# GLA heads of a hybrid decoder step: six half blocks of modulation in pairs beside three of the six tiles

## The chip, the core and the metric

The kernel runs on one core of one Trainium2 chip. The metric is device time in microseconds (us) of one execution. Below, TensorE (PE) multiplies matrices, VectorE (DVE) and ScalarE (ACT) work on whole tiles, GpSimd (POOL) issues some of the DMAs and does a little arithmetic, and SyncE (SP) issues most of the DMAs, in the order in which they are written.

## What is computed

One step of a decoder layer with 512 prompt tokens and 8 x 4 sampled tokens, width 2048, all in float32. Cut to what matters here:

```python
mod = jnp.dot(jax.nn.silu(c), w_ada[l]) + b_ada[l]              # 9 rows of c, 6 x 2048 columns
sh1, sc1, g1, sh2, sc2, g2 = jnp.split(mod[:, None, :], N_MOD, axis=-1)
h = rmsnorm(x, g_mix[l]) * (1 + sc1) + sh1
z = jnp.dot(h, w_in[l])
zq, zk, zv, zu, gq, gk, gv, gg, ga = jnp.split(z, split_idx, axis=-1)
# windowed attention of zq, zk, zv -> o_a; pooling mixer of zu -> o_b
log_a = jax.nn.log_sigmoid(jnp.dot(ga, w_a2[l]) + b_a2[l]) / GLA_GATE_TAU
o_c, S = gla_mixer(gq, gk, gv, log_a, S0)                       # 4 heads, keys 128, values 256, chunks of 32
o_c = rmsnorm(o_c, g_gla[l]) * jax.nn.silu(gg)
x = x + g1 * jnp.dot(concat([o_a, o_b, o_c]), w_out[l])
h2 = rmsnorm(x, g_ffn[l]) * (1 + sc2) + sh2
gate, up = jnp.split(jnp.dot(h2, w_gu[l]), 2, axis=-1)
x = x + g2 * jnp.dot(jax.nn.silu(gate) * up, w_down[l])         # then a last rmsnorm
```

The modulation `mod` has 12288 columns. sh1 and sc1 are needed at the start; the rest (g1, sh2, sc2, g2) only after the heads, so it is worked out piece by piece beside the input projection.

## The kernel before

**Stages.** Eight whole blocks of 512 columns of the modulation come first (0 to about 135 us). Then the input projection runs tile by tile: k, v, q0 to q3, ga, four tiles of the pooling input, and four GLA heads of six tiles each (gq, gk, gv0, gv1, gg0, gg1; about 330 to 771 us). Then follow the output projection and the FFN, to the end.

**A tile** is 128 columns of w_in. TensorE runs k = 0 to 15 over the 2048 rows, six matmuls for each k (L1951 and after; the weights are split in a high and a low part, three products for each of two halves of the tokens). The weights of a tile come as two loads of 512 KB into RW, are split by ScalarE (`hi`, WH) and VectorE (`lo`, WL) three loads ahead, and the result, in one of two pairs of banks of PJ, is copied out by ScalarE (`evacuate`), which counts in `freed`. `project` takes a table of side jobs: after k it runs the jobs noted for k.

**A half block** is 256 columns of the remaining modulation: step b, numbered through, 32 in all. `ada_half` (L1907) runs 64 matmuls over four slots AR0 to AR3, 512 KB each, 16 per slot in groups of four, and counts `ada_used` after each slot (on the profile, L1913). Its result lies in the pair of banks of PJ that the tile does not use, so it first waits until the tile before has been evacuated (`freed`). ScalarE copies the rows to ADAR (`rows`, L874, counts `ada_rows`), `turn_rows` (L1917; on the profile L1925) turns them by four matmuls into the second bank of the pair, and VectorE adds the bias into MOD (`mod_part`, L1291, counts `mod_done`). A tile does not begin before the `mod_done` of all steps before its own.

**Beside each tile of a head** stands one half block. `beside` (L2236) names the tile, the k after which the half runs, the k after which it is turned, and the head's own jobs: o_turn (the head before, beside gq at k = 4), gates and pool_group (beside gk), k_by_token and inside (beside gv0), v_turn(0) (gv1), v_turn(1), dec_outs and six pairs of chunks (gg0), two pairs, block_out and four seq_pairs (gg1). dec_outs writes into the bank pair of the half block, and does not wait for `freed` itself, since the half before it did.

**Orders written out by hand.** ScalarE and VectorE run through the same heads, each in one order: `hi(v + LEAD)`, the head's steps, `head_rows` (ScalarE) or `head_mod` (VectorE), `hi(v + (1 + LEAD))`, and so on. SyncE issues all weight loads in one queue: at loop step t it issues `load(t + RAW)`, which waits until the weights of t are used, and at the first half of each tile ahead of it `load_half(x)` (L599), the eight transfers of 256 KB for the next half block; each of its slots waits until the half block before has used that slot. So a half's load runs from one half block to the next. GpSimd writes a head's state out at its end (SS, SD), and reads HP and the next head's SD (1 MB) when the head's output has been mixed (`mixed`, by VectorE after o_turn).

Of the kernel before, what the change touches and what calls it, by code (L numbers as in the profile page):

```python
# [141 lines left out]


def hb_in_head(h, name):

    return A_FIRST + 8 + len(HEAD_TILES) * h + HEAD_TILES.index(name)

# [106 lines left out]
def program(nc, ctx, ins, outs):  # L254
# [317 lines left out]
    def _(sp):  # L572
# [39 lines left out]
        for t in range(T_OUT):  # L612
            if t >= T_W["q0"] and t % 2 == 0 and t != T_W["ga"]:
                x += 1
                if x < N_HB:
                    load_half(x)
            load(At(t + RAW))
# [232 lines left out]
    def _(a):  # L850
# [141 lines left out]
        for h in range(GH):  # L992
            def head_rows(name):
                rows(hb_in_head(h, name), (at(h, name)[0] + 1).mod(2))

# [10 lines left out]
            head_rows("gq")  # L1006
            hi(v + (1 + LEAD))
            a.wait_ge(S["att_stored"], NB)
            a.wait_ge(S["kv_out"], 16 * 6)
# [3 lines left out]
            hi(v + LEAD)  # L1013
            head_rows("gk")
            a.wait_ge(S["pool_mm"], h + 1)
# [22 lines left out]
            head_rows("gv0")  # L1038
            hi(v + (1 + LEAD))
            evacuate(m, v + 1, GV[0][:, :])  # L1040

# [3 lines left out]
            head_rows("gv1")  # L1045
            hi(v + (1 + LEAD))
            evacuate(m, v + 1, GV[1][:, :])

# [4 lines left out]
            a.activation(OTD[:, :], dec_out(m), ACT.Copy).then_inc(S["out_sq"], 1)  # L1053
            head_rows("gg0")
            hi(v + (1 + LEAD))
# [12 lines left out]
            a.activation(VR[:, 1, :], VR[:, 0, :], ACT.Sqrt, bias=eps, scale=1.0 / DV).then_inc(S["norm_rms"], 1)  # L1068
            head_rows("gg1")
            hi(v + (1 + LEAD))  # L1070
# [204 lines left out]
    def _(d):  # L1275
# [195 lines left out]
        for h in range(GH):  # L1471
            def head_mod(name):
                mod_part(hb_in_head(h, name), (at(h, name)[0] + 1).mod(2))

# [15 lines left out]
            if h:  # L1490
                mix_head(h - 1)
            lo(v + (1 + LEAD))
            head_mod("gq")

# [22 lines left out]
                .then_inc(S["to_last"], 1)  # L1517
            head_mod("gk")
            d.wait_ge(S["exp_b"], h + 1)
# [18 lines left out]
            d.tensor_tensor(GK[:, :], GK[:, :], EN[:, :], ALU.mult).then_inc(S["k_decayed"], 1)  # L1538
            lo(v + LEAD)
            lo(v + (1 + LEAD))  # L1540
            d.wait_ge(S["k_decayed"], h + 1)
# [3 lines left out]
            for n in range(2):  # L1545
# [6 lines left out]
                .then_inc(S["a_masked"], 1)  # L1552
            head_mod("gv0")

            v = at(h, "gv1")[1]
            lo(v + LEAD)
            lo(v + (1 + LEAD))
            head_mod("gv1")

            v = at(h, "gg0")[1]  # L1560
            lo(v + LEAD)
            for c in range(12):
                if c == 4:
                    lo(v + (1 + LEAD))
                if c == 8:
                    head_mod("gg0")
                update(c)
# [16 lines left out]
            for b in range(2, 4):  # L1584
                seq_update(b)
            head_mod("gg1")
            d.wait_ge(S["norm_rms"], h + 1)
# [299 lines left out]
    def _(e):  # L1887
# [41 lines left out]
        def ada_beside(m, b, k_half, k_turn):  # L1929
# [6 lines left out]
            return {k_half: [half], k_turn: [lambda: turn_rows(b, (m + 1).mod(2))]}  # L1936

        def joined(*sides):
            out = {}
            for s in sides:  # L1940
                for k, jobs in s.items():
                    out.setdefault(k, []).extend(jobs)
            return out
# [191 lines left out]
        for h in range(GH):  # L2135
# [75 lines left out]
            def dec_outs():  # L2211

                out = dec_out(at(h, "gg0")[0])
                e.wait_ge(S["state_in"], 16 * (h + 1))
                e.wait_ge(S["q_by_seq"], h + 1)
                for n in range(3):
                    for j in range(4):
                        x, y = (ATD[:, 2 * DEC_T * j:2 * DEC_T * j + 32], GVT[:, NB, :]) if n == 2 else \
                            (QDM[:, 4 * n + j, :], SD[:, 2 * j + n, :])
                        mm = e.matmul(out[32 * j:32 * j + 32, :], x, y, start=(n == 0), stop=(n == 2),  # L2220
                                      skip_group_check=True)
                mm.then_inc(S["dec_out_mm"], 1)
# [12 lines left out]

            def beside(name, k_half, k_turn, *sides):  # L2236
                b = hb_in_head(h, name)
                m, v = at(h, name)
                project(m, v, joined(*sides, ada_beside(m, b, k_half, k_turn)), b)

            beside("gq", 6, 11, {4: [lambda: o_turn(h - 1)]} if h else {})
            beside("gk", 4, 10, {2: [gates], 5: [pool_group]})
            beside("gv0", 6, 12, {4: [k_by_token], 9: [inside]})
            beside("gv1", 6, 11, {4: [lambda: v_turn(0)]})
            def chunks_of(k, n):
                jobs = [lambda: pair_up(n)]
                return {k: [lambda: block_out(n // 2 - 1)] + jobs if n and n % 2 == 0 else jobs}

            beside("gg0", 4, 10, {3: [lambda: v_turn(1)], 6: [dec_outs]}, *[chunks_of(5 + 2 * n, n) for n in range(6)])
            beside("gg1", 5, 10, chunks_of(1, 6), chunks_of(3, 7), {5: [lambda: block_out(NB - 1)]},  # L2250
                   {k: [lambda n=n: seq_pair(n)] for n, k in enumerate((7, 9, 12, 14))})
# [290 lines left out]
```

## Time and profile before

| | us |
|---|---|
| three timed runs | 2430.22, 2431.30, 2428.72; median 2430.22 |
| the profiled execution | 2430.17 |
| its span, first to last instruction | 2428.0 |
| TensorE busy (matmuls) | 2319.4 (96% of the span) |
| VectorE, ScalarE, GpSimd busy | 1551.2, 922.2, 238.6 |

A line of the profile names the source line, the engine, the operation and the tiles as out<-in. A busy TensorE is not one at its peak. What matters is the chain of work that ended last: the span followed back from the last instruction, at each step to what released it. A piece of another engine or of a DMA on that chain is time in which TensorE waited. "issue" on it is time for which the profile shows no cause.

### The profile page before, as it was taken

How to read it: one execution, taken by the hardware profiler on the slowest of the kernel's cores; microseconds unless marked ns; L12 is line 12 of the kernel's file. 1: busy time of each engine (PE TensorE's matmuls, PEld its weight loads, DVE VectorE, ACT ScalarE, POOL GpSimd, SP SyncE). 2: the span in 40 equal slices, each digit the busy share in tenths (PEclk: the TensorE clock that was granted, in tenths of full speed). 3: DMA queues.
4: the chain of work that ended last, by engine and by line, in shares of the span. 5: the costliest groups of instructions: out<-in, count | busy, mean ns of one | idle time of the engine just before them, and what ended most of it. 6: DMA issues, size and time to landing. Idle time of an engine off the chain costs nothing.

```text
span 2428.0 us, 44374 instructions
## 1 busy us (share of the span) xinstructions
PE 2319.4 (96%) x18645; PEld 2172.0 (89%) x18645; DVE 1551.2 (64%) x2240; ACT 922.2 (38%) x1328; POOL 238.6 (10%) x289
## 2 busy tenths in 40 slices
PE   5679999999999999899999999999999989999996
PEld 1179888888897999899999999999999989999996
DVE  0442642333335223787887888788778778888898
ACT  2122442423234222654444444444444433333443
POOL 3150140000000111100000000000000211011131
PEclk9889999999999999999999999999999999999998
DMA  9956455656563433223443443344344676365552
GB/s 336 332 177 210 155 155 191 217 169 214 176 227 107 172 114 103 109 103 137 169 153 119 159 156 128 137 169 161 118 162 154 259 262 228 133 216 189 181 215 89
DMA packets 191079, 422.43 MB, mean 174 GB/s; under 512 B 14693, under 2 KB 116885, under 8 KB 188833
## 3 DMA queue, kind: packets, MB, share of 16 engines
q1 hardware_dynamic: 171072, 341.35, 40.8%
q0 software_dynamic: 17216, 73.78, 8.7%
q10 hardware_dynamic: 2592, 4.46, 0.5%
q8 instruction: 148, 2.42, 0.4%
q14 instruction: 51, 0.41, 0.0%
HBM read 365.45 MB, written 54.08 MB: 173 GB/s over the span
## 4 chain that ended last, share of the span: by engine, by line
PE 91%; DMA 3%; DVE 2%; issue 2%; ACT 1%; POOL 0%; SPq 0%; DVEq 0%; POOLq 0%; ACTq 0%
PE PJ L2339 28%; PE PS L2339 28%; PE PJ L1960 25%; DMA AR<-in_weights 3%; PE PJ L1913 2%; PE PJ L1903 1%; PE PJ L2304 1%; PE PS L2195 1%; PE PJ L1925 1%; PE PJ L2281 1%; DVE HS L1802 0%; PE PS L2304 0%; DVE X L1880 0%; PE PS L2233 0%; PE PS L2198 0%
## 5 line engine op out<-in xcount | busy, mean ns | idle before, releaser
L2339 PE MATMUL PS<-HS,WO 128*128 128x272 f32 x5376 | 687.0, 289 | 10.5 <-issue 9.8
L2339 PEld LDWEIGHTS PS<-HS,WO 128*128 128x128 f32 x5376 | 682.0, 189 | 12.0 <-issue 12.0
L2339 PE MATMUL PJ<-HS,WO 128*128 128x272 f32 x5376 | 683.6, 289 | 0.0
L2339 PEld LDWEIGHTS PJ<-HS,WO 128*128 128x128 f32 x5376 | 680.4, 189 | 0.0
L1120 ACT ACTIVATE WO<-GR 128x1024 fp32r<-128x1024 f32 (+1 forms) x462 | 477.1, 1033 | 512.0 <-PE PS L2339 247.3
L1655 DVE TENSOR_TENSOR WO<-GR,WO 128x1024 fp32r<-128x1024 f32 (+1 forms) x462 | 555.8, 1203 | 120.3 <-ACT WO L1120 120.2
L1960 PE MATMUL PJ<-HH,WH 128*128 128x272 f32 x1568 | 345.8, 302 | 7.3 <-issue 2.5
L1960 PE MATMUL PJ<-HL,WH 128*128 128x272 f32 x1568 | 325.5, 289 | 0.0
L1960 PE MATMUL PJ<-HH,WL 128*128 128x272 f32 x1568 | 325.5, 289 | 0.0
L1279 DVE TENSOR_TENSOR WL<-RW,WH 128x1024 fp32r<-128x1024 f32 x102 | 132.7, 1305 | 271.1 <-ACT WH L855 270.8
L1960 PEld LDWEIGHTS PJ<-HH,WH 128*128 128x128 f32 x1568 | 247.2, 190 | 41.2 <-issue 33.2
L1960 PEld LDWEIGHTS PJ<-HL,WH 128*128 128x128 f32 x1568 | 248.2, 190 | 0.0
L1960 PEld LDWEIGHTS PJ<-HH,WL 128*128 128x128 f32 x1568 | 247.2, 190 | 0.0
L855 ACT ACTIVATE WH<-RW 128x1024 fp32r<-128x1024 f32 x102 | 107.2, 1054 | 152.4 <-PE PJ L1960 152.4
L1903 PE MATMUL PJ<-AR,CS 128*32 128x512 f32 x256 | 69.1, 692 | 52.4 <-DMA AR<-in_weights 52.2
L1903 PEld LDWEIGHTS PJ<-AR,CS 128*32 128x32 f32 x256 | 10.0, 115 | 105.8 <-DMA AR<-in_weights 89.1
L814 POOL DMA_DIRECT2D HS<-act_parts x91 | 64.8, 713 | 345.7 <-PE PJ L2339 233.6
L819 POOL DMA_DIRECT2D X<-x_kept x4 | 2.3, 573 | 895.7 <-PE PJ L2339 889.2
L1678 DVE TENSOR_TENSOR W<-W,PS 128x272 f32<-128x272 f32 x132 | 57.3, 434 | 43.1 <-PE PS L2339 42.9
L1671 DVE TENSOR_TENSOR GR<-GR 128x1024 f32<-128x1024 f32 (+1 forms) x66 | 78.8, 1194 | 6.9
L1291 DVE TENSOR_TENSOR MOD<-PJ,PR 128x66 f32<-128x66 f32 (+1 forms) x40 | 9.5, 238 | 114.0 <-PE PJ L1925 114.0
L1678 DVE TENSOR_TENSOR W<-W,PJ 128x272 f32<-128x272 f32 x132 | 57.4, 435 | 39.0 <-PE PJ L2339 39.0
(311 smaller groups left out, 1867.8 us busy)
## 6 DMA issues: line engine op xcount, KB each, us to landing
GR<-in_weights SPq DMA_DIRECT2D x264, 512.0 KB, 6.7
AR<-in_weights SPq DMA_DIRECT2D x256, 256.0 KB, 4.5
RW<-in_weights SPq DMA_DIRECT2D x102, 512.0 KB, 4.5
HS<-act_parts POOLq DMA_DIRECT2D x91, 544.0 KB, 6.2
act_parts<-SQ SPq DMA_DIRECT2D x40, 952.0 KB, 6.9
AR<-in_weights SPq DMA_DIRECT2D x64, 512.0 KB, 5.4
MIX<-in_xT SPq DMA_DIRECT2D x1, 4352.0 KB, 17.6
X<-in_xT POOLq DMA_DIRECT2D x4, 1088.0 KB, 10.4
```

The costliest lines, as they stand in the source:

```text
L814: g.dma_start(HS[:, HS_AT[QUARTER[i]], :, at:at + 2, :].bitcast(F32), XQ[QUARTER[i], :, :, c:c + 2, :])\
L855: a.activation(WH[v.mod(HIS)][:, :], RW[v.mod(RAW)][:, :], ACT.Copy).then_inc(S["hi"], 1)
L1120: a.activation(split_part(n, 0), operand(n), ACT.Copy).then_inc(S["w_hi"], 1)
L1279: d.tensor_tensor(WL[v.mod(RAW)][:, 0:n], RW[v.mod(RAW)][:, 0:n], WH[v.mod(HIS)][:, 0:n].bitcast(F32), ALU.subtract).then_inc(S["lo"], 1)
L1655: d.tensor_tensor(split_part(n, 1), operand(n), split_part(n, 0).bitcast(F32), ALU.subtract)\
L1671: d.tensor_tensor(a12, a12, a11, ALU.subtract).then_inc(S["combined"], 1)
L1678: d.tensor_tensor(out[:, :], dst[:, :], src, ALU.add).then_inc(S["sums"], 1)
L1903: mm = e.matmul(PJ[j:j + CP, 2 * pair, :], CS[:, k, :], AR[n % AS][:, 512 * c:512 * c + 512], start=(k < 4), stop=(k >= KT - 4))
L1913: mm = e.matmul(PJ[CP * x:CP * x + CP, 2 * pair, 0:HB], CS[:, 4 * s + x, :], AR[n % AS][:, HB * x:HB * x + HB], start=(s == 0), stop=(s == ...
L1925: mm = e.matmul(PJ[:, 2 * pair + 1, NSEQ * f:NSEQ * f + NSEQ], made[:, P * f:P * f + P], SEL[:, :], start=True, stop=True)
L1960: mm = e.matmul(out[w], x, y[:, k, HT * w:HT * w + HT], start=(k == 0 and n == 0), stop=(k == KT - 1 and n == 2))
L2339: mm = e.matmul(out, w[part], HS[:, HS_AT[QUARTER[i]], y, (2 * first + k) % (KT // 2), :], start=OPENS[i] and k == 0 and x == 0, stop=k == ...
```

## The change

In each head the six half blocks no longer stand one beside each tile. Two stand beside gq, two beside gv0 and two beside gv1, at k = 2 and k = 10, and are turned at k = 6 and k = 14; none stand beside gk, gg0 and gg1. The numbering of the steps (`hb_in_head`) follows. The second half of a pair waits for the copy of the first one's rows, its turn for the first one's addition into MOD. dec_outs gets the wait for `freed` of its own. SyncE issues the half loads at other places of its queue: in a head at the first halves of gq, gk, gv0, gv1, gg0 and at the second half of gv0. ScalarE and VectorE copy and add twice in the tiles that have pairs, VectorE the first time ahead of its second `lo`. The half blocks beside q0 to q3 and the pooling tiles stay as they are.

```diff
+HALVES = dict(gq=2, gk=0, gv0=2, gv1=2, gg0=0, gg1=0)
 def hb_in_head(h, name):
-    return A_FIRST + 8 + len(HEAD_TILES) * h + HEAD_TILES.index(name)
+    return A_FIRST + 8 + len(HEAD_TILES) * h + sum(HALVES[n] for n in HEAD_TILES[:HEAD_TILES.index(name)])
...
         for t in range(T_OUT):
-            if t >= T_W["q0"] and t % 2 == 0 and t != T_W["ga"]:
+            if t < T_HEAD - 1 and t >= T_W["q0"] and t % 2 == 0 and t != T_W["ga"]:
                 x += 1
-                if x < N_HB:
-                    load_half(x)
+                load_half(x)
+            elif t >= T_HEAD:
+                tile, part = divmod((t - T_HEAD) % 12, 2)
+                if (HEAD_TILES[tile], part) in (("gq", 0), ("gk", 0), ("gv0", 0), ("gv0", 1), ("gv1", 0), ("gg0", 0)):
+                    x += 1
+                    if x < N_HB:
+                        load_half(x)
             load(At(t + RAW))
...
-            def head_rows(name):
-                rows(hb_in_head(h, name), (at(h, name)[0] + 1).mod(2))
+            def head_rows(name, part=0):
+                rows(hb_in_head(h, name) + part, (at(h, name)[0] + 1).mod(2))
...
             head_rows("gq")
             hi(v + (1 + LEAD))
+            head_rows("gq", 1)
...
             hi(v + LEAD)
-            head_rows("gk")
             a.wait_ge(S["pool_mm"], h + 1)
...
             head_rows("gv0")
             hi(v + (1 + LEAD))
+            head_rows("gv0", 1)
...
             head_rows("gv1")
             hi(v + (1 + LEAD))
+            head_rows("gv1", 1)
...
-            head_rows("gg0")
...
-            head_rows("gg1")
...
+            head_mod("gq")
             lo(v + (1 + LEAD))
-            head_mod("gq")
+            head_mod("gq", 1)
...
-            head_mod("gk")
...
             lo(v + LEAD)
+            head_mod("gv0")
             lo(v + (1 + LEAD))
...
-            head_mod("gv0")
+            head_mod("gv0", 1)
...
             lo(v + LEAD)
+            head_mod("gv1")
             lo(v + (1 + LEAD))
-            head_mod("gv1")
+            head_mod("gv1", 1)
...
-                if c == 8:
-                    head_mod("gg0")
...
-            head_mod("gg1")
...
+        def half_after(m, b):
+            e.wait_ge(S["ada_rows"], b)
+            ada_half(b, (m + 1).mod(2))
+        def turn_after(m, b):
+            e.wait_ge(S["mod_done"], b)
+            turn_rows(b, (m + 1).mod(2))
...
             def dec_outs():
+                e.wait_ge(freed[(m + -1).mod(2)], left(m + -1))
...
-            def beside(name, k_half, k_turn, *sides):
+            def beside(name, *sides):
                 b = hb_in_head(h, name)
                 m, v = at(h, name)
-                project(m, v, joined(*sides, ada_beside(m, b, k_half, k_turn)), b)
+                if HALVES[name]:
+                    sides += (ada_beside(m, b, 2, 6), {10: [lambda: half_after(m, b + 1)], 14: [lambda: turn_after(m, b + 1)]})
+                project(m, v, joined(*sides), b)
-            beside("gq", 6, 11, {4: [lambda: o_turn(h - 1)]} if h else {})
-            beside("gk", 4, 10, {2: [gates], 5: [pool_group]})
-            beside("gv0", 6, 12, {4: [k_by_token], 9: [inside]})
-            beside("gv1", 6, 11, {4: [lambda: v_turn(0)]})
+            beside("gq", {4: [lambda: o_turn(h - 1)]} if h else {})
+            beside("gk", {2: [gates], 5: [pool_group]})
+            beside("gv0", {4: [k_by_token], 9: [inside]})
+            beside("gv1", {4: [lambda: v_turn(0)]})
...
-            beside("gg0", 4, 10, {3: [lambda: v_turn(1)], 6: [dec_outs]}, *[chunks_of(5 + 2 * n, n) for n in range(6)])
-            beside("gg1", 5, 10, chunks_of(1, 6), chunks_of(3, 7), {5: [lambda: block_out(NB - 1)]},
+            beside("gg0", {3: [lambda: v_turn(1)], 6: [dec_outs]}, *[chunks_of(5 + 2 * n, n) for n in range(6)])
+            beside("gg1", chunks_of(1, 6), chunks_of(3, 7), {5: [lambda: block_out(NB - 1)]},
```

## Rows read from the trace of the kernel before

**Rows 1.** The page, part 4: the chain that ended last, shares by engine.
```profile
PE 91%; DMA 3%; DVE 2%; issue 2%; ACT 1%; POOL 0%; SPq 0%; DVEq 0%; POOLq 0%; ACTq 0%
```
**Rows 2.** Windows: stretch, length, busy PE PEld DVE ACT POOL; granted clock, DMA share, GB/s.
```profile
495.50:605.90 110.40, 110.40 (x971) 93.48 (x974) 37.22 (x63) 35.28 (x57) 2.15 (x4) 1.00 0.59 194
...
716.30:803.00 86.70, 80.73 (x680) 68.37 (x680) 36.66 (x65) 29.43 (x52) 3.75 (x7) 1.00 0.48 172
...
803.00:812.00 9.00, 9.00 (x61) 9.00 (x61) 3.35 (x5) 2.77 (x4) 1.34 (x1) 0.82 0.20 64
```
**Rows 3.** Chain of waits, head 1 (gq, gv0): start, length (us), what, instructions merged.
```profile
554.00 0.44 PE PS L2124 x4
...
555.09 1.52 PE PJ L1960 x12
556.61 1.86 PE PJ L1913 x32
558.48 3.96 PE PJ L1960 x30
562.43 0.36 PE PJ L1925 x4
...
586.62 0.44 PE PS L2158 x4
...
587.41 1.70 PE PJ L1960 x12
...
593.45 0.89 PE PS L2168 x8
594.34 0.18 PE PS L2171 x2
...
597.32 6.09 PE PJ L1960 x48
```
**Rows 4.** Timeline of SyncE's queue: start, length, issues of three half loads.
```profile
537.54 5.13 SPq L596 DMA_DIRECT2D AR<-in_weights  x8
...
557.24 5.31 SPq L596 DMA_DIRECT2D AR<-in_weights  x8
...
571.58 5.13 SPq L596 DMA_DIRECT2D AR<-in_weights  x8
```
**Rows 5.** Tile AR: landing of the eighth transfer, issued at 542.05, 561.94, 576.10.
```profile
DMA to landing us min/median/max: 5.5/5.5/5.5
...
DMA to landing us min/median/max: 8.0/8.0/8.0
...
DMA to landing us min/median/max: 6.6/6.6/6.6
```
**Rows 6.** Timeline of GpSimd at the seam of heads 0 and 1 (two of four).
```profile
551.31 0.55 POOL L775 DMA_DIRECT2D out_gla_dec<-SD  x1
...
558.00 0.54 POOL L771 DMA_DIRECT2D SD<-in_gla_state  x1
```
**Rows 7.** Tile SD: landing of that out_gla_dec.
```profile
DMA to landing us min/median/max: 5.4/5.4/5.4
```
**Rows 8.** Timeline of ScalarE, head 1, end of gk and start of gv0.
```profile
583.39 0.60 ACT L863 ACTIVATE GK<-PJ 128x544 f32<-128x544 f32 x1
...
587.09 0.60 ACT L1034 ACTIVATE KDT<-PS 128x512 f32<-128x512 f32 x1 [2.15 <-PE PS L2158]
```
**Rows 9.** Chain of waits, last head: gg1's half and the tile's end.
```profile
757.85 1.73 PE PJ L1913 x32
...
771.05 2.53 issue
```
**Rows 10.** Timelines of ScalarE and VectorE beside that tile; idle time before in brackets.
```profile
761.40 0.36 ACT L874 ACTIVATE ADAR<-PJ 128x256 f32<-128x256 f32 x1
...
772.86 0.62 ACT L863 ACTIVATE GG<-PJ 128x544 f32<-128x544 f32 x1
...
765.59 0.23 DVE L1291 TENSOR_TENSOR MOD<-PJ,PR 128x66 f32<-128x66 f32 x1 [0.44 <-PE PJ L1925]
```

More of the change, by code:

```diff
@@ L1471, in _, with head_mod @@
         for h in range(GH):
-            def head_mod(name):
-                mod_part(hb_in_head(h, name), (at(h, name)[0] + 1).mod(2))
+            def head_mod(name, part=0):
+                mod_part(hb_in_head(h, name) + part, (at(h, name)[0] + 1).mod(2))
             def update(c):
@@ L2211, in dec_outs @@
             def dec_outs():
-                out = dec_out(at(h, "gg0")[0])
+                m = at(h, "gg0")[0]
+                out = dec_out(m)
+                e.wait_ge(freed[(m + -1).mod(2)], left(m + -1))
                 e.wait_ge(S["state_in"], 16 * (h + 1))
```

## The prediction

> **What bounds the kernel now.** Three views were read, in this order. First the page: the chain that ended last runs over TensorE for 91% of the span [rows 1], so time is won or lost only where TensorE stops. Second the windows, with one window per GLA head, because the page is a mean over stages: in head 1 (495.5 to 605.9) TensorE is busy for 110.40 of 110.40 us at granted clock 1.00, and only the last head with what follows it has gaps (80.73 of 86.70) [rows 2]. Third the chain of waits through head 1, to see what TensorE does between the projections [rows 3]. It is unbroken: every half block (L1913, 1.86 us), every turn of its rows (L1925, 0.36) and every job of the head stands on the chain, and no piece is a wait. So the six half blocks cost TensorE some 13 us a head whatever tile they stand beside, and there is no gap in the heads that a new order could close. The change can only win outside the heads, or lose by opening a gap.
>
> **The change, part by part.** *TensorE's work* stays: 24 half blocks and 24 turns are moved, none removed. One thing differs: the half beside gg1 follows a block_out at the same k and takes 1.73 instead of 1.86 us on the chain [rows 3, 9]; a half on its own pays the switch, so 4 x 0.13 = 0.5 us is added.
>
> *ScalarE and VectorE.* The copy of the rows (ADAR, 0.36 us) and the addition into MOD (0.23 us) [rows 10] move with the halves. Each new wait has something in front of it. (a) The first half of a pair now starts at k = 2, some 18 matmuls or 2.4 us into the tile, and waits for the evacuation of the tile before. The latest is GK's: it ends at 583.99 [rows 8], and gv0 began at 586.62 - 3.93 = 582.69 (30 matmuls before k_by_token, by 3.96 per 30) [rows 3], so 1.3 us into the tile. Without its half and turn gk is 2.2 us shorter; the pooled product, which starts ScalarE's chain in gk, moves up by the half alone (1.86). The evacuation then ends 1.7 us into gv0, before 2.4: free, and 0.4 us for each further 0.4 if that cover goes. (b) Turns at k = 6 and 14 wait for ADAR, behind which lie, beside gv0 and gv1, two copies of turned blocks, the first of 0.60 us [rows 8], the second shorter; with ADAR they end at most 0.44 + 2 x 0.60 + 0.36 = 2.0 us after the transposes at k = 4 began, and the turn comes 0.80 + 1.70 = 2.5 us after [rows 3]: free. (c) Tiles gk, gv1 and gg0 now wait for a MOD of the turn at k = 14, one k (0.8 us) before; VectorE has nothing else queued there and needs 0.3: free. (d) gk, gg0 and gg1 lose the half that stood between jobs. The pairs of chunks already stand at two k's without one, so their VectorE updates keep up as they do now: free in heads 0 to 2. In the last head it is not: TensorE waits 2.53 us at 771.05 for GG's evacuation [rows 9, 10], at the end of a ScalarE chain that starts at block_out. That tile loses 1.73 + 0.36 = 2.1 us after block_out; ScalarE's chain gains 0.3 (no ADAR) and, as the reciprocal no longer stands behind a MOD that waits for the turn [rows 10], 1.3 in all. So the wait grows by 0.8.
>
> *SyncE and the loads.* This is the term that matters. A half needs 2 MB in four slots, which the next half reuses. Today a half's load has a whole tile: the issues shown are 14 to 20 us apart [rows 4]. In the new order four of six follow close: the second half beside gq, gv0 and gv1, and the first beside gv1, whose load is issued only after the second beside gv0 is used. The queue of SP issues the eight transfers in 5.1 to 5.3 us, the first 0.63 us after the half starts (556.61 to 557.24) [rows 3, 4]; the weight tile behind them in SP's queue is due later than that (k = 8, or the tile's end), so nothing else is held up. From first issue to the last landing a load takes 12.7 us (557.24: last issued at 561.94, landed 8.0 later), 11.1 (571.58) and 10.0 (537.54) [rows 4, 5]. The first met the 1 MB of SD read at 558.00 [rows 6], the last met little. So the fourth slot is there 0.63 + 10.0 = 10.6 us after the half before it started, and 13.3 when it meets SD.
>
> When is it needed? Summed from the chain [rows 3]: 12 matmuls after a job take 1.70 or 1.52, 24 after a half 3.96 x 24/30 = 3.17, 24 after a turn 6.09/2 = 3.05; the fourth slot comes 3/4 x 1.86 = 1.40 into the half.
> - gv0's second to gv1's first: 1.86 + 3.17 + 0.36 + 3.05 + 1.40 = 9.85, against 10.6: TensorE waits **0.8 us**, four times, 3.2. With the load of 571.58 it is 1.9, with no lateness 0.
> - gq's second in head 0 (no o_turn): the same sum, 0.8.
> - gv1's second: 1.86 + 1.70 + 0.80 + 1.70 + 0.36 + 3.05 + 1.40 = 10.9: just in time, 0 (up to 0.9).
> - gv0's second, behind k_by_token and inside: 1.86 + 1.70 + 0.80 + 1.70 + 0.36 + 2.3 + 1.07 + 0.95 + 1.40 = 12.1: 0 (in head 0, where SD's first read may meet it, up to 1.2, kept for the range).
> - gq's second in heads 1 to 3, with o_turn (1.10): 1.86 + 1.70 + 1.10 + 1.52 + 0.36 + 3.05 + 1.40 = 11.0. Alone, 0. But here POOL moves the state: out_gla_dec issued at 551.31, 1.2 us into gq, landing 5.4 later, and SD read 2.9 us after o_turn's end (555.09 to 558.00) [rows 3, 6, 7]. In the new order the load is issued from 3.0 us into gq, so it runs 3.6 us beside the write, and the read starts at 9.9, before the load is home. The trace shows no such overlap; bounds are 0 and 13.3 - 11.0 = 2.3. Beside SD for 6 us a load lost 2.7; for 3.6 us that is 1.6, and the read takes part of the rest: 2.1 late, less the margin of 0.4, gives **1.7 us**, nearer to the row of 557.24. Three times, 5.1.
>
> The Trainium skill ("DMA: Bandwidth & Descriptors", section Queues, rings and completion order) says that each DMA engine takes turns between its queues packet by packet; by equal turns the load would lose half of 3.6 and of 4.7 us, 4.1 in all, and this term would be 11 instead of 5.1 us. The row of 557.24 speaks for less: 2.7 lost beside 6 us.
>
> **Sum.** 3.2 + 0.8 + 5.1 + 0.8 (last head) + 0.5 (switches) = 10.4 us. The profiled execution took 2430.17 us (2428.0 of span, 2.2 around it), within 0.1 us of the median 2430.22. Forecast 2430.2 + 10.4 = 2440.6 us, 0.4% slower. A measurement of this kernel can tell about 0.2%, 4.9 us, from no change.
>
> **The rivals.**
> *The loads are home in time* (this ends on the other side: no slower). If a load issued into an idle queue takes 9.3 us or less to the fourth slot instead of 10.0, all waits but the last head's vanish; it decides at a landing some 0.8 us sooner for gv1's first half, and at SD's traffic leaving gq's margin of 0.4 whole. For it speaks that in today's order nothing presses, so that SP's spacing and the landing tail, not the engines, may set the 10 us, and that the state's write has half passed when the load begins. Against it, even the load that met little traffic took 10.0. Price: 0.8 + 0.5, 2431.5 us.
> *The waits cost the clock too.* After the stop before 803 the granted clock was 0.82 over the next 9 us, which at the lower of its two levels (1.2 GHz) for part of them is 1.6 us lost; after the 2.53 us at 771 it stayed 1.00 [rows 2, 9]. If gq's waits come to 2.3 and cost a fall each, and the longer wait in the last head too, that adds 3 x 0.6 + 4 x 1.6 = 8.2: 2449 us. For it: the last head's wait grows to 3.3. Against it: gq's wait comes slot by slot with matmuls between.
> The Trainium skill ("TensorE: Matmul & The Clock Gate", section HAM oscillation — how this bites in real kernels) states this as a rule against bursts of matmuls split by waits on DMA; the stop at 771 shows one that cost no clock, the one before 803 one that did.
> *A faster kernel* would need a gap closed outside the heads, as at 771; the working above makes that one longer.
>
> **How the numbers follow.** Forecast (waits of 5 to 17 us in sum) 0.62; loads in time or nearly 0.22; clock and heavier contention 0.12; faster by a way not seen 0.04. The forecast's own range is 2435 to 2447. The range reaches down into the second case and up over the third: 2432 to 2451. Slower by over 0.2%: 0.62 + 0.12 = 0.74; within 0.2%: 0.22; faster: 0.04.
>
> **What would show it.** In the changed kernel's chain, pieces of DMA into AR appear in each head: ahead of the last matmuls of gq's second half (longest in heads 1 to 3) and of gv1's first; none ahead of gv0's second. Between two heads the period goes from 110.4 to about 113 us. The wait at the end of the last head goes from 2.5 to 3.3. The pieces of L1913 and L1925 keep count and length. The prediction is wrong if the heads still show no wait, if TensorE waits for ScalarE or VectorE at k = 2, 6 or 14 (a cover misjudged), or if the loads' time from issue to landing differs from today's by more than a microsecond.

## The result, and the profile after

The changed kernel takes 2452.82 us (median of four runs, 2449.61 to 2455.08) against 2430.68 of the kernel before beside it: a ratio of 1.0091 [1.0078, 1.0103], slower by 22 us. The forecast was 2440.6 with a range up to 2451. The sign and the place were right; the size was less than half of what came.

The profiled execution of after took 2455.08 us, 24.9 more than the profiled one of before. The page, part 4 (share of the chain that ended last, by engine; compare [rows 1]):

```profile
PE 87%; DMA 6%; DVE 2%; SPq 2%; issue 2%; ACT 1%; POOL 0%; DVEq 0%; POOLq 0%; ACTq 0%
```

TensorE's 91% have become 87%; DMA went from 3 to 6%, and SyncE's queue, which stood at 0, has 2%. ScalarE and VectorE did not change. What is late next is a load and its issuing, not an engine.

The windows of after (stretch, length, busy PE PEld DVE ACT POOL; granted clock, DMA share, GB/s): heads 1 and 2, each from the start of gq's first half to the next head's, then three stretches at the lower clock.

```profile
446.70:566.20 119.50, 113.06 (x967) 94.60 (x967) 37.47 (x64) 35.31 (x57) 2.16 (x4) 0.97 0.55 179
566.20:677.30 111.10, 110.88 (x967) 93.19 (x966) 37.43 (x64) 35.30 (x57) 2.16 (x4) 1.00 0.57 193
460.30:467.10 6.80, 4.36 (x23) 3.55 (x24) 0.00 (x0) 0.39 (x1) 0.00 (x0) 0.50 0.27 109
692.40:699.20 6.80, 6.26 (x31) 5.45 (x32) 0.00 (x0) 0.38 (x1) 0.00 (x0) 0.50 0.04 14
798.30:801.60 3.30, 3.30 (x16) 3.30 (x16) 1.92 (x4) 1.81 (x4) 0.00 (x0) 0.50 0.29 119
```

The head of before took 110.40 us without a gap [rows 2]. Head 2 of after takes 111.10, nearly the same; head 1 takes 119.50, with 6.4 us of them idle and 6.80 at the lower of the two clock levels (0.50, that is 1.2 of 2.4 GHz). Two heads that run the same instructions differ by 8.4 us: whatever this is, it isn't a fixed cost of the new order. (In before gq's halves start at 336, 446, 557 and 667 us, so what the rows and the prediction call head 1 is the end of head 1 and the start of head 2. The periods there are 110.2 to 110.4 us, so no number hangs on it.)

The chain of waits of after (start, length in us, what, instructions merged): gq's second half in head 1 (its landing and last slots), gv1's first half in head 1, then the landings that stand on the chain in heads 2 and 3, and the last head's wait.

```profile
453.87 8.83 DMA AR<-in_weights
462.74 1.08 PE PJ L1920 x8
463.83 4.71 PE PJ L1977 x24
...
503.13 5.51 DMA AR<-in_weights
508.69 0.64 PE PJ L1920 x8
...
572.41 5.01 DMA AR<-in_weights
577.46 0.64 PE PJ L1920 x8
...
614.92 4.85 DMA AR<-in_weights
...
684.02 8.87 DMA AR<-in_weights
692.94 1.08 PE PJ L1920 x8
694.02 5.57 PE PJ L1977 x24
...
733.22 4.96 DMA AR<-in_weights
...
793.56 3.37 issue
```

Each piece of DMA is the eighth and last transfer of a half's load, and behind it stand eight of the half's 32 matmuls: TensorE had three slots and waited for the fourth, as the prediction said. (On the profile a half is 32 matmuls, eight to a slot, not the 64 and 16 of the section on the kernel before.) Such a piece is not all waiting, as the section on time before has it: of the 8.83 us in head 1 TensorE worked on for the first 4.1 and stood for 4.73 (458.01 to 462.74), of the 8.87 in head 3 it stood for 4.48. TensorE's waits in heads 1 and 3 (total, times, longest):

```profile
PE PJ L1920 <- DMA AR<-in_weights: 6.4, 2, 4.7
...
PE PJ L1920 <- DMA AR<-in_weights: 4.7, 2, 4.5
```

In head 2 the transfer lands 5.01 us after its issue, in heads 1 and 3 after 8.83 and 8.87, though it is the same transfer of 256 KB. In those two the eight matmuls take 1.08 instead of 0.64, and the 24 of the projection behind them 4.71 and 5.57 instead of 3.20: that is the clock. The last line answers to the 2.53 of [rows 9].

What was put beside that load is on the queues' timelines. First SyncE's (the eight issues of gq's second load, heads 1 to 3), then GpSimd's (the state written out, and the two reads of the next head; idle time before in brackets):

```profile
447.39 7.09 SPq L599 DMA_DIRECT2D AR<-in_weights  x8
...
566.90 6.12 SPq L599 DMA_DIRECT2D AR<-in_weights  x8
...
678.02 6.61 SPq L599 DMA_DIRECT2D AR<-in_weights  x8
```

```profile
445.56 0.54 POOL L783 DMA_DIRECT2D out_gla_dec<-SD  x1
...
453.81 0.54 POOL L778 DMA_DIRECT2D HP<-in_head_params  x1 [7.71 <-DVE MIX L1467]
454.34 0.54 POOL L779 DMA_DIRECT2D SD<-in_gla_state  x1
...
573.31 0.54 POOL L778 DMA_DIRECT2D HP<-in_head_params  x1 [7.69 <-DVE MIX L1467]
...
684.44 0.54 POOL L778 DMA_DIRECT2D HP<-in_head_params  x1 [7.69 <-DVE MIX L1467]
```

Two things happen to the load. While the state is written, SyncE needs 6.1 to 7.1 us for eight issues that took 5.1 to 5.3 in [rows 4], and the load's first packet moves 2.6 us after the first issue, where it was 1.3 in heads 1 to 3 of before. (Eight issues took up to 6.4 us at other places of these heads too, so the stretch is not all the write's.) And GpSimd's reads come 8.2 us after its write was issued (445.56 to 453.81) and 6.4 after SyncE's first issue, in each of the three heads, at about the moment of the eighth issue: 0.06 us before it in head 1 (453.81 against 453.87), 0.42 after it in head 3, 0.90 after it in head 2. The two that were not 0.9 us ahead landed 3.8 us later. From first issue to last landing the three loads take 15.3 us (447.39 to 462.70), 10.5 and 14.9.

What happens then can be read from the trace's DMA packets, of which it has time, queue and size. The load is 2048 packets of 1 KB, the read of the state 128 of 8 KB. When the read's first packet of 8 KB moves, 258, 0 and 14 packets of the load are left in heads 1, 2 and 3; the load with none left is the one that landed in 5.01 us. In head 3 the last nine come 0.35 us apart, up to 692.22: that is as long as one packet of the read (0.31 us) and one of the load (0.05) by turns. (The trace does not say which engine moved which packet, so the turns are read from the spacing.) The two queues from 458.0 to 460.5, while TensorE stands in head 1 (q0 is GpSimd's, q1 SyncE's; packets, MB, share of 16 engines):

```profile
q0 software_dynamic: 86, 0.68, 70.2%
q1 hardware_dynamic: 100, 0.21, 24.9%
```

The packets are nearly one for one, and SyncE's queue gets less than a third of the bytes of the other. (35 of its 100 are packets of 4 KB of the weights behind the load.)

**The sum, measured.** A half block without a wait takes 1.9 us from its first matmul to its last; what is over is lost.

| term | predicted | measured |
|---|---|---|
| gq's second half, heads 1 to 3 | 5.1 (bounds 0 to 6.9) | 5.6 + 0.3 + 5.1 = 11.0 |
| gq's second half, head 0 | 0.8 | 1.0 |
| gv0's second to gv1's first half | 3.2 | 0 + 1.9 + 0.3 + 0.4 = 2.6 |
| gv0's halves, head 0 | 0 (range only, to 1.2) | 0.5 + 1.3 = 1.8 |
| last head's wait | 0.8 | 3.37 - 2.53 = 0.8 |
| lower clock | 0 (a rival) | (4.36 + 6.26 + 3.30) / 2 = 7.0, of which 1.2 stand in gq's rows already (eight matmuls in 1.08 instead of 0.48, twice): 5.8 |
| switches | 0.5 | not seen: a head without long waits takes 110.4 to 110.9 |
| start of the heads, not of the change | | 1.5 |
| sum | 10.4 | 24.5 of 24.9 |

(At the lower level a matmul takes twice its time, so half of TensorE's busy time there is lost. One more fall is in both kernels and cancels: 3.4 us behind a stop of 2.48, from 802.8 in before and 829.0 in after.)

### The profile page after: what moved, and what is told of

Same layout as the page of the kernel before. It is cut to its first block, busy times and chain, and to the rows that moved or that the text cites. A ratio compares the mean times of both kernels' runs of the same rounds, so it can differ in the third digit from the quotient of the medians.

```text
span 2452.9 us, 44374 instructions
## 1 busy us (share of the span) xinstructions
PE 2331.7 (95%) x18645; PEld 2176.4 (89%) x18645; DVE 1548.2 (63%) x2240; ACT 922.5 (38%) x1328; POOL 238.9 (10%) x289
## 4 chain that ended last, share of the span: by engine, by line
PE 87%; DMA 6%; DVE 2%; SPq 2%; issue 2%; ACT 1%; POOL 0%; DVEq 0%; POOLq 0%; ACTq 0%
PE PJ L2360 28%; PE PS L2360 28%; PE PJ L1977 22%; DMA AR<-in_weights 6%; PE PJ L1920 2%; SPq L599 2%; PE PJ L1910 1%; PE PJ L2325 1%; PE PS L2212 1%; PE PJ L2302 1%; PE PJ L1932 0%; PE PS L2325 0%; DVE HS L1809 0%; DVE X L1887 0%; PE PS L2252 0%
## 5 line engine op out<-in xcount | busy, mean ns | idle before, releaser
L2360 PE MATMUL PS<-HS,WO 128*128 128x272 f32 x5376 | 686.3, 289 | 10.5 <-issue 9.8
```

What stands on the lines that cost most here:

```text
L2360: mm = e.matmul(out, w[part], HS[:, HS_AT[QUARTER[i]], y, (2 * first + k) % (KT // 2), :], start=OPENS[i] and k == 0 and x == 0, stop=k == ...
```

## The experiments

Ratios are to the kernel before on the same chip. The rows of waits come from the view of TensorE's waits over the GLA heads (326 to 775 us; those on "issue", at the end of the last head, over 765 to 800): total, times, longest.

**The changed kernel again.** If the mechanism of the state's traffic is a fixed overlap, the same heads must be hit; if it is a race of two queues, others may be. No edit.

> The changed kernel as it is, again, as the level that the others of this call are read against. All theories: 2450 to 2455 us. The theory (gq's second load in heads 1 to 3 ends behind GpSimd's read of HP and SD, or just ahead of it) expects the waits of TensorE on AR to differ from head to head and from run to run: some 5 us lost in a head whose last transfer is issued within half a microsecond of the read, under 1 us in a head where it is issued a microsecond earlier. The rival (the load is simply too slow for gq) expects the same loss in heads 1, 2 and 3.

2453.34 us, 1.0087 [1.0070, 1.0104]. The waits and the chain of waits of this run, then GpSimd's reads of HP in the same three heads:

```profile
PE PJ L1920 <- DMA AR<-in_weights: 16.5, 9, 5.3
...
451.46 8.82 DMA AR<-in_weights
...
571.52 9.67 DMA AR<-in_weights
...
690.10 5.41 DMA AR<-in_weights
```

```profile
451.44 0.54 POOL L778 DMA_DIRECT2D HP<-in_head_params  x1 [7.71 <-DVE MIX L1467]
...
571.92 0.54 POOL L778 DMA_DIRECT2D HP<-in_head_params  x1 [7.69 <-DVE MIX L1467]
...
690.66 0.54 POOL L778 DMA_DIRECT2D HP<-in_head_params  x1 [7.69 <-DVE MIX L1467]
```

This time heads 1 and 2 lost 5.5 and 6.0 us, and head 3 only 1.1. Over six cases of two runs, the transfer lands in 8.8 to 9.7 us when it is issued at most 0.4 us ahead of HP's read, and in 5.0 to 5.4 when it is 0.6 or 0.9 ahead. It is a race: the read comes 6.4 us after SyncE's first issue in all six, and how long the eight issues take (6.1 to 7.1 us) decides what is left of the load. Here 124, 63 and 0 of its packets were left when the first 8 KB of the read moved, so none in the two cases that went free, and 14 to 258 in the four that did not.

**The read later.** GpSimd reads the next head's state only when gq's second half has been used; the write stays where it was.

```diff
+            if h:
+                g.wait_ge(S["ada_used"], ADA_V * A_FIRST + AS * (8 + 6 * h + 2))
             g.dma_start(SD[:, :, :], ins["gla_state"][h]).then_inc(S["state_in"], 16)
```

> GpSimd reads the next head's SD only after the second half beside gq has used its slots; HP is read where it was. Theory (the read of 1 MB gets ahead of the load's last transfer): that transfer lands some 5 us after its issue as the others do instead of 8.8, the loss in gq goes from 5.7, 0.4, 5.2 us in heads 1 to 3 to at most 1.3 each, the clock no longer falls in heads 1 and 3 (6.8 us each at the lower level), and the kernel takes some 2439 us. Rival (the load is slow by itself, with the state's write beside it): the waits stay at 4 us or more and the kernel stays above 2448.

2443.09 us, 1.0052 [1.0036, 1.0068]: 10 us of the loss are gone.

```profile
PE PJ L1922 <- DMA AR<-in_weights: 7.5, 8, 2.2
```

No wait is above 2.2 us (4.7 in after, 5.3 in its second run), and the three eighth transfers land in 6.5, 5.4 and 5.7 us. In head 1 SyncE still needs 6.75 us for the eight issues: that part is not the read's. There gq's second half still lost 2.4 us where at most 1.3 was expected. Behind that wait of 2.2 us, in head 1, TensorE still runs 3.4 us at the lower clock (457.5 to 460.9, granted 0.50), and the time is 4 us over the 2439 expected.

**The write later too.** Write and read of the state both follow gq's second half.

```diff
+                g.wait_ge(S["ada_used"], ADA_V * A_FIRST + AS * (8 + 6 * h + 2))
+                g.dma_start(outs["gla_dec"][h - 1], SD[:, :, :]).then_inc(S["state_out"], 16)
+                g.wait_ge(S["state_out"], 16 * h)
             g.dma_start(SD[:, :, :], ins["gla_state"][h]).then_inc(S["state_in"], 16)
...
-            g.dma_start(outs["gla_dec"][h], SD[:, :, :]).then_inc(S["state_out"], 16)
```

> The write of the state (out_gla_dec, 1 MB) and the read of the next one both come after gq's second half has used its slots; only SS goes out and HP comes in before. If the write's share is what stretches the issue of the load (7.1 us instead of 5.2 in head 1), the load now takes 10.0 to 10.5 us, the second half beside gq waits 0 to 0.4 us in heads 1 to 3, and the kernel takes some 2437 us, 2 us under the one with the read alone moved. If the read is all, both take the same within a microsecond. If neither (the load is too slow by itself), it stays above 2448.

2438.39 us, 1.0025 [1.0015, 1.0035]. SyncE's issues in head 1 and TensorE's waits:

```profile
445.15 5.13 SPq L599 DMA_DIRECT2D AR<-in_weights  x8
```

```profile
PE PJ L1928 <- DMA AR<-in_weights: 4.8, 7, 1.1
```

The eight issues are back at 5.13 us in heads 1 and 2 (5.91 in head 3), the first packet moves 1.3 to 1.5 us after the first issue, gq's second half loses 1.1, 0 and 0 in heads 1 to 3, and the clock stays up there. So write and read each have their part: the write by the later start and the stretched issues of the load, the read by the landing. Both taken away, 15 of the 21 us that the change lost beside it are back (2453.34 - 2438.39). What stays, 6.1 us, is near the 5.3 that the prediction had apart from gq's term, though a fall of the clock behind the last head's wait, which it had put at nothing, is in it.

**The wait without the clock.** 36 matmuls whose results nobody uses stand ahead of the fourth slot of gq's second half in heads 1 and 3, so that TensorE is busy while it waits.

```diff
+                if fill and s == AS - 1:
+                    fill()
...
+                for _ in range(36):
+                    e.matmul(PS[:, 3, 0:HT], WH[(v + 1).mod(HIS)][:, 0:P], HH[:, 0, 0:HT], start=True, stop=True)
```

> The changed kernel with 36 matmuls (4.6 us of them, result unused) ahead of the fourth slot of gq's second half in heads 1 and 3, so that TensorE works where it waited. Theory (the clock falls because TensorE stands still for over 4 us): the granted clock stays 1.00 there, and the 4.3 us that the fall costs come back: some 2449 us against 2453 of the changed kernel. Rival (it falls for another reason, such as the half blocks' small matmuls close together): clock and time stay as in the changed kernel or worse.

2454.79 us, 1.0092 [1.0069, 1.0114]: as slow as the change itself, not 2449. Windows of head 1 and of its second half:

```profile
445.20:561.70 116.50, 115.64 (x1005) 97.64 (x1004) 37.42 (x64) 35.31 (x57) 2.16 (x4) 1.00 0.56 184
...
455.00:463.00 8.00, 7.95 (x79) 6.62 (x72) 0.01 (x1) 0.39 (x1) 0.00 (x0) 1.00 0.69 253
```

The clock stays at 1.00 where it fell in after, and head 1 takes 116.50: the two halves lose 5.0 and 1.0 us, and what is left is 110.5. So in the rows the clock is apart from the wait. The time as a whole doesn't show it. In the profiled run the race cost head 3 less than in after: its transfer landed at 688.94, but the fill held the fourth slot until 691.31. That cost 2.3 us, as much as the clock saved in head 1 (4.36 / 2 = 2.2). For the sum this run is inconclusive, and the price of the clock had to be had elsewhere (below).

**One half beside gq.** The pair beside gq is parted again, one half to gq and one to gk; the pairs beside gv0 and gv1 stay.

```diff
-HALVES = dict(gq=2, gk=0, gv0=2, gv1=2, gg0=0, gg1=0)
+HALVES = dict(gq=1, gk=1, gv0=2, gv1=2, gg0=0, gg1=0)
...
+                if HALVES[name] == 1:
+                    sides += (ada_beside(m, b, *((6, 11) if name == "gq" else (4, 10))),)
```

> One part undone: gq and gk have one half block each again (at k = 6 and k = 4, as before the change), the pairs beside gv0 and gv1 stay, gg0 and gg1 have none. Theory (half to two thirds of the loss is gq's second load and the clock that falls behind it): no wait beside gq and gk, no lower clock in heads 1 to 3, gv1's first half still waits 0.3 to 2.7 us a head, the last head's wait stays at 3.4, and the kernel takes 3 to 6 us more than the kernel before. Rival (pairs cost wherever they stand): 10 us or more above the kernel before.

2439.72 us, 1.0039 [1.0024, 1.0054], some 9 us over before where 3 to 6 were expected. No wait beside gq or gk; gv1's first half waits 0.83, 0.65 and 0.74 in heads 1 to 3, which is the 0.8 of the prediction's sum almost to the tenth. The rest is head 0 (1.4 and 0.9 beside gv0) and the last head:

```profile
PE PJ L1977 <- issue: 3.4, 1, 3.4
```

```profile
780.20:787.00 6.80, 5.15 (x23) 5.18 (x24) 4.94 (x8) 4.82 (x8) 0.89 (x2) 0.50 0.55 225
```

The last head's longer wait costs 0.8 by itself and a fall of the clock behind it, here 5.15 / 2 = 2.6 us. That is what the expectation left out.

**gv0's second half earlier**, at k = 9, on top of the kernel with the state moved late, so that gv1's first load starts one k sooner.

```diff
-                    sides += (ada_beside(m, b, 2, 6), {10: [lambda: half_after(m, b + 1)], 14: [lambda: turn_after(m, b + 1)]})
+                    second = 9 if name == "gv0" else 10
+                    sides += (ada_beside(m, b, 2, 6), {second: [lambda: half_after(m, b + 1)], 14: [lambda: turn_after(m, b + 1)]})
```

> The kernel with the state's write and read late, and gv0's second half at k = 9 instead of 10, so that gv1's first load starts 0.8 us sooner. Theory (gv1's first half waits because its load has 9.85 us and takes some 10.6): its waits (1.3, 0.4, 0.9 us in heads 1 to 3 of the kernel it is made from, 0.9 in head 0) fall by up to 0.8 each, gv0's second half still does not wait in heads 1 to 3 (margin 1.5 less 0.8), and the kernel takes some 2 us less than the one it is made from: 2436 to 2437. Rival (that wait is contention and moves along): the same waits, the same time.

2437.68 us, 1.0032 [1.0019, 1.0045]. The waits:

```profile
PE PJ L1928 <- DMA AR<-in_weights: 1.8, 5, 0.8
```

gv1's first half waits in no head any more: 0.8 us of distance was what it lacked, as the sum from half to half had it. (gv0's second half lost 0.5 in head 1, where nothing was expected.) The expected 2 us don't show in the time: the median is 0.7 lower than that of the kernel it is made from, but the ratios to before are 1.0025 for that one and 1.0032 for this.

**The price of the clock.** In the kernel before, where nothing waits for a load in the heads, TensorE is stopped once, in gq of head 1, until ScalarE has done a chain of small copies (26 of them; in a second kernel 14).

```diff
+            if h == 1:
+                for n in range(STOP):
+                    a.wait_ge(S["stop"], n)
+                    a.activation(TB[:, :], eps, ACT.Copy).then_inc(S["stop"], 1)
...
+            stop = {10: [lambda: e.wait_ge(S["stop"], STOP)]} if h == 1 else {}
```

> The kernel before, with one stop of TensorE put into gq of head 1: at k = 10 it waits until ScalarE has run through 26 copies of one column, each after the one before (some 5 us in all). Half blocks, loads and DMAs stay as in the kernel before. Theory (a stop of 4 to 5 us alone lets the clock fall): the granted clock goes to the lower level once in head 1, for 3 to 7 us, and head 1 takes the stop and 1.5 to 2.5 us more than 110.4. Rival (it is the half blocks close together, not the stop): the clock stays 1.00 and head 1 takes 110.4 and the stop alone.

> The kernel before with the same stop in gq of head 1 made shorter: 14 copies instead of 26, a stop of about 2.1 us instead of 4.9. Theory: a stop of this length costs itself and lets the clock fall at most once for 3.4 us, which costs up to 1.7: head 1 takes 112.5 to 114.2 us. If the clock falls for 6.8 us as behind the long stop, length is not what decides, and head 1 takes 115 or more.

With 26 copies 2437.26 us, 1.0027 [1.0016, 1.0038]: TensorE stops for 4.9 us. The windows of head 1 and of the stretch behind the stop:

```profile
444.50:562.80 118.30, 113.38 (x970) 96.25 (x969) 37.26 (x64) 40.45 (x83) 2.15 (x4) 0.97 0.54 181
...
453.70:460.50 6.80, 5.94 (x26) 5.94 (x27) 0.23 (x1) 0.71 (x4) 0.00 (x0) 0.50 0.59 200
```

With 14 copies 2433.97 us, 1.0012 [1.0003, 1.0021]: it stops for 2.1.

```profile
446.10:558.80 112.70, 110.59 (x967) 93.48 (x966) 37.17 (x64) 38.03 (x71) 2.16 (x4) 1.00 0.58 190
```

The long stop costs 118.3 - 110.4 = 7.9 us: 4.9 of itself and 5.94 / 2 = 3.0 of clock (up to 2.5 was expected), with no load involved. The short one costs 112.7 - 110.4 = 2.3: its own length and nothing else. (Its time is 4.0 us over before, not 2.3: in its profiled run the clock also fell behind the last head's wait.) So a wait like those of heads 1 and 3 in after carries some 2 to 3 us with it, and one of 2.1 carried none. That is why the sum of after is 24.5 and not the 17.5 that is left without the 7.0 of clock.

**The last head's wait.** In the kernel before, VectorE's addition for gg1's half is moved behind the norm, so that the reciprocal doesn't queue behind it.

```diff
-            head_mod("gg1")
             d.wait_ge(S["norm_rms"], h + 1)
             d.reciprocal(VR[:, 2, :], VR[:, 1, :]).then_inc(S["norm_r"], 1)
...
+            head_mod("gg1")
             for b in range(4, DEC_B):
```

> The kernel before, with VectorE's addition of gg1's half into MOD moved behind the reciprocal of the norm and the two scalings in each head. Theory of the last head's wait (the reciprocal stands behind a MOD that waits for the turn at k = 10): the reciprocal comes 0.8 to 1.3 us sooner and the wait of 2.53 us at the end of the last head shrinks to 1.2 to 1.7; the time as a whole moves by about 1 us, less than can be told from no change. Rival (the copies of HH set that wait, whenever the norm is there): it stays at 2.5.

2429.93 us, 0.9996 [0.9986, 1.0006]: no difference. The wait did shrink, from 2.53 to 1.88, but in this run the clock fell behind it:

```profile
774.00:777.40 3.40, 3.14 (x14) 3.17 (x15) 3.40 (x6) 3.40 (x7) 0.98 (x2) 0.50 0.91 366
```

which takes back 3.14 / 2 = 1.6. In a further kernel, on top of this edit, only four of ScalarE's copies into HH stay ahead of the last evacuation of GG, and the others follow it; and the same evacuation was put into the kernel with the late state and gv0's half at k = 9.

```diff
-                for k in range(EARLY):
+                for k in range(EARLY // 2):
                     a.activation(HH[:, k, :], MIX[:, k, :], ACT.Copy).then_inc(S["h_hi"], 1)
             evacuate(m, v + 1, GG[1][:, :], ACT.Silu)
+            if h == GH - 1:
+                for k in range(EARLY // 2, EARLY):
+                    a.activation(HH[:, k, :], MIX[:, k, :], ACT.Copy).then_inc(S["h_hi"], 1)
```

> The kernel with the norm first (x6), and in the last head only four of the eight copies of HH ahead of GG's evacuation, four behind it. The evacuation then comes 4 x 0.56 = 2.2 us sooner; the wait of 1.9 us at the end of the last head goes to 0 to 0.3 and the clock does not fall there. Expected: 2.5 us (and the 1.7 of a fall where there was one) under the kernel before, 2427 to 2429; at the edge of what can be told from no change. If VectorE's later sums set the start of the output projection instead, the wait returns behind o_turn and the time stays.

> The pairs with every cause taken away that the runs have shown: state written and read late, gv0's second half at k = 9, and the evacuation of the last GG ahead of four copies. Theory (the pairs cost only what their loads, the last head and the clock cost): waits of 1 to 3 us left in head 0 and under 1 in the others, no fall of the clock from 340 to 800 us, the last head's wait 1.0 to 1.2 us instead of 3.4; in all 2 to 4 us over the kernel before. Rival (some cost is left that is none of these): 6 us or more over it.

On the kernel before: 2427.15 us, 0.9986 [0.9978, 0.9995], 2.8 us under the kernel before. Its wait and the clock behind it:

```profile
PE PJ L1963 <- issue: 0.8, 1, 0.8
```

```profile
767.00:945.00 178.00, 173.81 (x1381) 172.22 (x1381) 61.62 (x92) 47.59 (x60) 27.32 (x20) 1.00 0.43 144
```

In the rows the wait gives 2.53 - 0.76 = 1.8 us of this. Before has one more fall at 802.8, behind its stop of 2.48 us, worth 3.4 / 2 = 1.7; this run has the same stop and no fall behind it. So the gain is not all the wait's.

On the pairs: 2434.45 us, 1.0018 [1.0007, 1.0029]; the last wait is 1.2 us and the clock stays at 1.00 from 340 to 775 us, but the loads still cost

```profile
PE PJ L1931 <- DMA AR<-in_weights: 5.7, 8, 1.1
```

mostly in head 0 (0.8, 1.4 and 2.6). So with gq's race and the falls of the clock in the heads taken away, gv1's first half at waits of 0.6 or less and the last head's at 1.2, the pairs are still 2434.45 - 2427.15 = 7.3 us behind the same evacuation without pairs. Of this 5.7 are the waits on loads and 0.4 the longer last wait. They are 4.5 us behind before, where 2 to 4 were expected. No version of the pairs seen here gains.

## Why the prediction was too small

**What held.** The bound was read rightly: the heads had no gap to close, so the new order could only open one, and it did, at the fourth slot of the second of two close loads. TensorE waits neither for ScalarE nor for VectorE in the heads, so the covers at k = 2, 6 and 14 and the chunks without their half were rightly costed at nothing. gq's second half in head 0 was 1.0 for 0.8, the last head's wait 0.8 for 0.8. gv1's first half came at 2.6 for 3.2, but that is luck: the four heads lost 0, 1.9, 0.3 and 0.4 where each was to lose 0.8, and 4.6 in the second run. In the kernel with one half beside gq its wait was 0.65 to 0.83. The distance from half to half held for gq's second half within 0.2 us: with the load's first issue 0.63 us after the half before starts and the fourth slot needed at 11.0, loads of 15.3, 10.5 and 14.9 us come 4.9, 0.1 and 4.5 late, and TensorE stood for 4.73, 0.13 and 4.48. These terms rest on one sum along the chain [rows 3] and one time of a load [rows 4, 5], and both were measured at the place they were used for.

**The step that failed** is the load's time ahead of gq's second half in heads 1 to 3: "2.1 late, less the margin of 0.4, gives 1.7 us". It measured 5.6, 0.3 and 5.1, with loads of 15.3, 10.5 and 14.9 us where the prediction had 10.0 alone and 12.7 at worst. The bound above it, 2.3, was taken from the one load of before that met the state's read [rows 5, 6]; there the read stood early in the load. In the new order it comes at the load's last transfer, and two things of that place have no row in before: beside the write the load's first packet moves 1.3 us later and SyncE's issues stretch by 1 to 2 us, and a transfer issued together with the read lands 3.8 us later, its last packets taking turns with packets eight times their size. The kernels that take the read alone and then the write as well out of the load's way show both. A bound "from the nearest row" was no bound here, since in that row the two transfers met at another phase.

The Trainium skill ("DMA: Bandwidth & Descriptors", section Queues, rings and completion order), which the prediction set aside, has the engines take turns between queues packet by packet. The packets of this trace agree as far as they show it: 86 against 100 in the 2.5 us shown above, and single ones 0.35 us apart at the end; only beside the write did none of the load's move (below). What the prediction made of it was equal shares of time, by which the term was 11 us. The three heads do sum to 11.0, and to 12.6 in the second run, but that is luck: equal shares would have given each head some 3.7, and the heads show 0.3 or over 5 (1.1 or over 5 in the second run), by whether any of the load was left.

**The rival that came true with it** is the clock, at a chance of 0.12. It was held unlikely as "gq's wait comes slot by slot with matmuls between". In heads 1 and 3 the wait is one stop of 4.5 us or more ahead of the fourth slot, not several small ones, and behind it the clock stood at 0.50 for 6.8 us. The prediction priced a fall at 1.6; measured are 2.2 and 3.1 in after and 3.0 in the kernel with one stop and no load. The two misses hang together: had gq's wait been the 1.7 forecast, the clock was open, since behind a stop of 2.1 us it stayed and behind the 2.2 of the kernel with the late read it fell for 3.4. Together they are 5.9 + 5.8 = 11.7 of the 14.1 us by which the profiled sum missed.

**Smaller ones.** gv0's halves in head 0 lost 0.5 and 1.3. The second was kept for the range (up to 1.2) and should have stood in the sum: the prediction named SD's first read as what that load may meet, and in after it is issued 0.3 us behind the load's first issue (367.73 against 367.41), and the load takes 13.2 us; no run moved it, so this is argued, not shown. For the first half's 0.5 the prediction had nothing. The switches (0.5) did not show: a half beside gg1 took 1.91 us from its first matmul to its last in before, the others 1.93, so the 0.13 read from the chain was not a cost. And the last head's wait of 3.37 took the clock down each of the seven times that it occurred, so that its 0.8 became 0.8 + 1.65 = 2.4 in after and 0.8 + 2.6 = 3.4 in the kernel with one half beside gq.

**What stays open.** Why eight issues beside the same write take 6.1 us in one head and 7.1 in another, which decides the race. Why the load's packets wait for some 1.3 us beside the write without any turn of their own: from 448.0 to 449.5 GpSimd's queue alone moves data. And what decides the clock behind a stop of some 2 to 2.5 us.

## What to carry to other kernels

When an order of work is packed closer, ask of each load that now has a short time which transfers of other queues fall on its last piece and whether their packets are larger, and take their worst meeting as the upper bound, not the one meeting that the old trace happens to show. A longer stop of TensorE is to be priced with the clock behind it: here every one of 3.37 us or more brought a fall, worth half of TensorE's busy time while it lasted. And before loads are moved, look at the waits that the old kernel already has: the one at the end of the last head gave 1.8 of the 2.8 us gained by putting an addition and a few copies later.

## What the runs showed of the hardware

A 256 KB transfer of SyncE's queue that is issued within 0.4 us of GpSimd's reads (HP and the state) lands 8.8 to 9.7 us after its issue; with 0.6 to 0.9 us of lead it lands in 5.0 to 5.4. The last packets of 1 KB that are left of the load when the read's packets of 8 KB (0.31 us each) move come 0.35 us apart (nine in head 3 of after), as by turns of one to one. Beside a state's write from GpSimd's queue eight issues of SyncE took 6.0 to 7.1 us (nine loads of three runs), and the first packet moved 2.4 to 2.9 us after the first issue; with the write moved it was 5.1 to 5.9 and 1.3 to 1.5 (three loads).

The clock behind a stop of TensorE, all in stretches where it was at 1.00 before: it stayed at 1.00 behind stops of 0.76, 1.19 and 2.11 us, behind 2.50 in the second run of after (gv1's first half, head 1), and behind 2.53 us in before and in the kernel with 26 copies; it fell to 0.50 for 3.4 us behind 1.88, behind 2.2 with the late read, and behind 2.55 in the kernel with 14 copies, and to 0.50 behind 3.37 us seven times out of seven and behind every stop of 4.5 us or more. Behind the stop of 2.48 us that each of the 13 profiled runs has some 27 to 30 us behind the last head's wait it fell for 3.4 us in ten and stayed in three. So at about 2 to 2.5 us the length alone did not decide, and a shorter wait can cost more than a longer one: 1.88 us with a fall of the clock cost 1.88 + 1.57 = 3.45 by its rows, 2.53 without one 2.53.
